# Output projection of the 32 sample rows as plain f32 products on four column sets, with the token tiles taken in another order and expert selection in two parts

### What does this kernel compute?

```python
def token_mixers(...):
    ...
    merged = g[:, :, 0] * y_a + g[:, :, 1] * y_b + g[:, :, 2] * y_m
    return merged @ w_o, sc_new, cv_new, h_new

def hier_moe(x2, w_rg, b_rg, w_re, b_re, w_e_in, w_e_out):
    gp = jax.nn.softmax((x2 @ w_rg) + b_rg)               # 4 groups
    g_w, g_idx = lax.top_k(gp, 1)
    elog = ((x2 @ w_re) + b_re).reshape(T, 4, 8)          # 32 experts
    ep = jax.nn.softmax(elog[jnp.arange(T), g_idx])
    e_w, e_idx = lax.top_k(ep, 2)
    gate = g_w[:, None] * e_w / jnp.sum(e_w)
    # tokens are sorted by expert into blocks, each block goes through its expert's
    # two matrices, (silu(gate) * up) @ w_e_out, and the results are added back
    ...

def decoder_layer(l, x, ...):
    mix, ... = token_mixers(x, ...)
    x = layer_norm(ALPHA * x + mix, ln1_g, ln1_b)
    ffn = hier_moe(x, ...)
    return layer_norm(ALPHA * x + ffn, ln2_g, ln2_b)
```

### What does the change do?

The samples' projection no longer uses the split parts. It multiplies the unsplit `merged` by the unsplit slab in `raw`, once per piece, with the 32 token rows as stationary operand in four column sets of TensorE that each take 128 of the output columns. A slab of `raw` may then be overwritten only after TensorE has used it, so the last four slabs are loaded by `load_used`, each after the products of the slab that it replaces. The tiles of the right half go in the order 3, samples, 2, 1, 0. Selection is done in two parts: tiles 2, 3 and 4 while TensorE works on tile 0, and tiles 0 and 1 at the end. The running sum `before` goes from the last tile to the first. The loads of the first experts' weights move behind the slab loads.

```diff
+SCOL = D // (2 * NQ)
+LN_ORDER = (3, 4, 2, 1, 0)
+EARLY = 2
...
-            stream(S0["M"] + RING + KT, N_M + N_O - RING - KT, 4)
+            stream(S0["M"] + RING + KT, N_M - KT, 4)
...
+            def load_used(pair_):
+
+                b = S0["O"] + RING + pair_
+                sp_.wait_ge(w_free, b + 1)
+                sp_.dma_start(raw[:, b % RING], A["slabs"][b]).then_inc(raw_in[b % RING], 16)
+
+            load_used(0)
             fetch2(2)
+            load_used(1)
+            load_used(2)
+            load_used(3)
             sp_.wait_ge(Z["mg_t"], KT)
             fetch1(0)
             sp_.wait_ge(Z["mg_v"], KT)
+            sp_.wait_ge(w_lo, RING + DENSE)
+            sp_.wait_ge(Z["o_tile"], 2)
+            fetch2(0)
             fetch2(1)
-            sp_.wait_ge(w_lo, RING + DENSE)
-            fetch2(0)
-
-            def store_x1(t):
-                sp_.wait_ge(Z["ln_add"], t + 1)
+
...
+            def project_samples(half, pair_, kq):
+
+                b, k = S0["O"] + 4 * half + pair_, 2 * pair_ + kq
+                for c in range(NQ):
+                    r = nc.tensor.matmul(ps[SAMP * c:SAMP * c + SAMP, 4, half * SCOL:half * SCOL + SCOL], merged[:, k, SEQ:T],
+                                         raw[:, b % RING, kq * 512 + c * SCOL:kq * 512 + c * SCOL + SCOL], start=k == 0, stop=k == KT - 1)
+                return r
+
             for pair_ in range(KT // 2):
                 pe.wait_ge(w_lo, S0["O"] + pair_ + RING + 1)
                 for kq in range(2):
                     pe.wait_ge(Z["mg_v"], 2 * pair_ + kq + 1)
-                    for t in range(TT):
+                    project_samples(0, pair_, kq)
+                    for t in range(TT - 1):
                         r = project(0, pair_, kq, t, t)
                 r.then_inc(w_free, 1)
 
             def project_tile(t):
-                if t == 3:
-                    pe.wait_ge(Z["o_bank"], 2)
+                if t == 0:
+                    pe.wait_ge(Z["o_bank"], 1)
                 for pair_ in range(KT // 2):
-                    if t == 0:
+                    if t == LN_ORDER[0]:
                         pe.wait_ge(w_lo, S0["O"] + 4 + pair_ + RING + 1)
                     for kq in range(2):
-                        r = project(1, pair_, kq, t, (TT + t) % 8)
-                    if t == TT - 1:
+                        r = project(1, pair_, kq, t, (8 - t) % 8)
+                    if t == 0:
                         r.then_inc(w_free, 1)
-                if t < TT - 1:
+                if t:
                     r.then_inc(Z["o_tile"], 1)
...
+            project_tile(3)
+            for pair_ in range(KT // 2):
+                for kq in range(2):
+                    r = project_samples(1, pair_, kq)
+            r.then_inc(Z["o_tile"], 1)
+            project_tile(2)
+            pe.wait_ge(Z["o_bank"], TT - 1)
+            turn_tile(0)
             project_tile(1)
-            project_tile(2)
-            pe.wait_ge(Z["o_bank"], TT)
-            turn_tile(0)
-            project_tile(3)
             turn_tile(1)
             pe.wait_ge(Z["ln_in"], 80)
             logits(0)
             turn_tile(2)
-            project_tile(4)
             logits(1)
-            for t in range(3, TT):
-                turn_tile(t)
-                logits(t - 1)
-            logits(TT - 1, True)
+            logits(2)
+            project_tile(0)
+            turn_tile(3)
+            logits(3)
+            turn_tile(4)
+            logits(4)
...
+            for t in range(TT - 1):
+                row = x1[:, t, 0:512]
+                v.scalar_tensor_tensor(row, row, ALPHA, ps[:, t, :], ALU.mult, ALU.add).then_inc(Z["o_bank"], 1)
+            for t in range(TT - 1):
+                dve.wait_ge(Z["o_bank"], t + 1)
+                c_.done(v.bn_stats(lstat[:, t, 0], x1[:, t, 0:512]))
+            c_.done(v.memset(lg[:, TT - 1], 0.0))
+
+            def norm_tile(i):
...
+                if t < CHUNKS:
+                    v.scalar_tensor_tensor(row, row, ALPHA, ps[0:n, (8 - t) % 8, :], ALU.mult, ALU.add).then_inc(Z["o_bank"], 1)
+                else:
+                    for c in range(NQ):
+                        part_ = x1[0:n, t].rearrange("p (h c j) -> p c h j", h=2, c=NQ)[:, c]
+                        r = v.scalar_tensor_tensor(part_, part_, ALPHA, ps[n * c:n * c + n, 4, 0:2 * SCOL].rearrange("p (h j) -> p h j", h=2),
+                                                   ALU.mult, ALU.add)
+                        if c < NQ - 1:
+                            c_.done(r)
+                    r.then_inc(Z["o_bank"], 1)
+                    c_.sync()
+                dve.wait_ge(Z["o_bank"], TT - 1 + i + 1)
...
+            def choose(a, b, last):
+
+                n_t = b - a
+                rows_ = slice(a, b)
+                bc3 = lambda ap, n_: ap[:, rows_].unsqueeze(2).to_broadcast([P, n_t, n_])
...
+                full = min(b, TT - 1)
+                logits_ = ps[:, 6 if last else 1, 0:TT * (NG + NE)].rearrange("p (t e) -> p t e", t=TT)
+                if b == TT:
+                    c_.done(v.tensor_tensor(lg[0:SAMP, TT - 1], logits_[0:SAMP, TT - 1], br[0:SAMP], ALU.add))
+                do(v.tensor_tensor(lg[:, a:full], logits_[:, a:full], br[:].unsqueeze(1).to_broadcast([P, full - a, NG + NE]), ALU.add))
+                groups, experts = lg[:, rows_, 0:NG], lg[:, rows_, NG:].rearrange("p t (g e) -> p t g e", g=NG)
...
+                r = v.tensor_tensor(Msel[:, rows_], o1[:, rows_], o2[:, rows_], ALU.add)
+                if last:
+                    r.then_inc(Z["r2_v"], 1)
+                else:
+                    do(r)
+                    do(v.tensor_scalar(Msel[:, TT - 1], Msel[:, TT - 1], cst[:, C_VAL:C_VAL + 1], None, ALU.mult))
+
+            for i in range(TT - 1):
+                norm_tile(i)
+            c_.done(v.memset(before[:, TT - 1], 0.0))
...
+            choose(EARLY, TT, False)
+            for t in range(TT - 1, EARLY - 1, -1):
+                do(v.tensor_tensor(before[:, t - 1], before[:, t], Msel[:, t], ALU.add))
+            norm_tile(TT - 1)
+            dve.wait_ge(Z["lg_mm"], 2)
+            choose(0, EARLY, True)
             dve.wait_ge(Z["r2_v"], 1)
-            do(v.tensor_copy(before[:, 1], Msel[:, 0]))
-            for t in range(1, TT):
-                r = v.tensor_tensor(before[:, t + 1], before[:, t], Msel[:, t], ALU.add)
-                if t < TT - 1:
-                    do(r)
-            r.then_inc(Z["r2_v"], 1)
+            do(v.tensor_tensor(before[:, 0], before[:, 1], Msel[:, 1], ALU.add))
+            v.tensor_tensor(before[:, TT], before[:, 0], Msel[:, 0], ALU.add).then_inc(Z["r2_v"], 1)
```

More of the change, by code:

```diff
@@ L560, in _, with store_x1 @@
             sp_.wait_ge(Z["mg_v"], KT)
+            sp_.wait_ge(w_lo, RING + DENSE)
+            sp_.wait_ge(Z["o_tile"], 2)
+            fetch2(0)
             fetch2(1)
-            sp_.wait_ge(w_lo, RING + DENSE)
-            fetch2(0)
-            def store_x1(t):
-                sp_.wait_ge(Z["ln_add"], t + 1)
+            def store_x1(i):
+                t = LN_ORDER[i]
+                sp_.wait_ge(Z["ln_add"], i + 1)
                 n_ = min(T, t * P + P) - t * P
@@ L1014, in project_tile, with turn_tile @@
                         r.then_inc(w_free, 1)
-                if t < TT - 1:
+                if t:
                     r.then_inc(Z["o_tile"], 1)
[L1018 to L1022, removed]
+            def turn_tile(i):
+                t, n = LN_ORDER[i], P if LN_ORDER[i] < CHUNKS else SAMP
+                pe.wait_ge(Z["ln_add"], i + 1)
+                if i >= 2:
+                    pe.wait_ge(Z["tr_a"], i - 1)
@@ L1023, in turn_tile, with logits @@
                 for k in range(KT):
-                    r = nc.tensor.transpose(ps[:, 2 + 2 * (t % 2) + k // 4, (k % 4) * P:(k % 4) * P + P], x1[:, t, k * P:k * P + P],
-                                            ident)
+                    r = nc.tensor.transpose(ps[:, 2 + 2 * (i % 2) + k // 4, (k % 4) * P:(k % 4) * P + n], x1[0:n, t, k * P:k * P + P],
+                                            ident[0:n, 0:n])
                 r.then_inc(Z["tr_mm"], 1)
-            def logits(t, last=False):
-                pe.wait_ge(Z["tr_a"], t + 1)
+            def logits(i):
+                t, n = LN_ORDER[i], P if LN_ORDER[i] < CHUNKS else SAMP
+                pe.wait_ge(Z["tr_a"], i + 1)
@@ L1030, in logits @@
                 for k in range(KT):
-                    r = nc.tensor.matmul(ps[:, 6, t * (NG + NE):(t + 1) * (NG + NE)], x1T[:, t % 2, k], wr[:, k],
+                    r = nc.tensor.matmul(ps[0:n, 1 if t >= EARLY else 6, t * (NG + NE):(t + 1) * (NG + NE)], x1T[:, i % 2, k, 0:n], wr[:, k],
                                          start=k == 0, stop=k == KT - 1)
-                if last:
+                if i in (EARLY, TT - 1):
                     r.then_inc(Z["lg_mm"], 1)
-            project_tile(0)
+            project_tile(3)
```

(89 more changed lines are left out.)

### What does the profiler show before the change?

One profiled execution on the slowest core, in us unless ns is written; L12 is line 12 of the kernel. 1 busy time (PEld: TensorE's weight loads), 2 busy tenths in 40 slices (PEclk: granted clock), 3 DMA queues, 4 the chain that ended last, 5 costly groups with the idle time before them and its releaser, 6 DMA issues.

```text
span 1605.2 us, 34710 instructions
## 1 busy us (share of the span) xinstructions
PE 1488.1 (93%) x14398; PEld 1195.7 (74%) x14398; DVE 696.3 (43%) x1245; ACT 453.1 (28%) x874; POOL 178.4 (11%) x356
## 2 busy tenths in 40 slices
PE   7999999999899999999999979978977887998897
PEld 7999999999888999999988869764543443444442
DVE  5766666676779563223444325464111111111115
ACT  4534544545222452122344333112100000000000
POOL 1100000000000000000000000003433233333320
PEclk9999999999899999999999999988999998999989
DMA  5222445344438332362355462966999999999994
GB/s 202 73 85 87 121 154 158 114 120 152 165 138 296 119 93 82 103 216 82 103 194 210 149 245 79 385 267 240 420 422 421 423 420 423 386 412 419 421 404 175
DMA packets 86850, 368.26 MB, mean 229 GB/s; under 512 B 14296, under 2 KB 37536, under 8 KB 71712
## 3 DMA queue, kind: packets, MB, share of 16 engines
q1 hardware_dynamic: 80576, 357.37, 58.9%
q0 software_dynamic: 6144, 8.95, 1.6%
HBM read 344.81 MB, written 29.31 MB: 233 GB/s over the span
## 4 chain that ended last, share of the span: by engine, by line
PE 73%; DMA 18%; DVE 5%; ACT 2%; issue 1%; SPq 1%; DVEq 0%; POOLq 0%; POOL 0%; ACTq 0%
PE ps L634 36%; DMA arena<-in_w 16%; PE ps L1100 8%; PE ps L778 5%; PE ps L1119 4%; PE ps L992 3%; PE ps L883 3%; PE ps L865 3%; PE ps L729 1%; PE ps L726 1%; PE ps L915 1%; PE ps L894 1%; PE ps L1084 1%; DVE wl L1626 1%; PE ps L719 1%
## 5 line engine op out<-in xcount | busy, mean ns | idle before, releaser
L1100 PE MATMUL ps<-arena,xT 128*32 128x256 f32 x4096 | 257.9, 405 | 63.0 <-DMA arena<-in_w 62.5
L1626 DVE TENSOR_TENSOR wl<-raw,wh 128x1024 fp32r<-128x1024 f32 x151 | 183.4, 1222 | 169.8 <-ACT wh L1179 169.5
L1100 PEld LDWEIGHTS ps<-arena,xT 128*32 128x32 f32 x4096 | 132.4, 115 | 164.5 <-issue 53.4
L634 PE MATMUL ps<-xh,wh 128*128 128x272 f32 x1136 | 243.4, 295 | 4.0 <-DVE wl L1626 2.9
L634 PE MATMUL ps<-xh,wl 128*128 128x272 f32 x1136 | 235.0, 288 | 0.0
L634 PE MATMUL ps<-xl,wh 128*128 128x272 f32 x1136 | 234.3, 288 | 0.0
L634 PEld LDWEIGHTS ps<-xh,wh 128*128 128x128 f32 x1136 | 179.0, 188 | 14.9 <-issue 9.2
L634 PEld LDWEIGHTS ps<-xl,wh 128*128 128x128 f32 x1136 | 178.4, 188 | 0.0
L634 PEld LDWEIGHTS ps<-xh,wl 128*128 128x128 f32 x1136 | 177.5, 189 | 0.0
L1179 ACT ACTIVATE wh<-raw 128x1024 fp32r<-128x1024 f32 x151 | 158.1, 1055 | 38.7 <-PE ps L992 20.8
L2306 DVE TENSOR_TENSOR hbuf<-sg,ps 128x128 f32<-128x128 f32 x64 | 18.4, 288 | 299.4 <-ACT sg L1485 299.4
(11 more groups left out here) (422 smaller groups left out, 2358.6 us busy)
## 6 DMA issues: line engine op xcount, KB each, us to landing
arena<-in_w SPq DMA_DIRECT2D x96, 2048.0 KB, 30.9
raw<-in_slabs SPq DMA_DIRECT2D x151, 512.0 KB, 4.3
bc<-acs_dram SPq DMA_DIRECT2D x16, 512.0 KB, 5.9
hs<-in_h SPq DMA_DIRECT2D x16, 512.0 KB, 5.4
out_h_sample<-hs SPq DMA_DIRECT2D x16, 512.0 KB, 4.3
kv<-in_kT SPq DMA_DIRECT2D x8, 1024.0 KB, 5.0
kv<-in_vc SPq DMA_DIRECT2D x4, 1024.0 KB, 7.9
kvx<-in_vc SPq DMA_DIRECT2D x2, 2048.0 KB, 12.2
```

The source lines that it names most:

```text
L634: r = nc.tensor.matmul(ps[:, 2 * (ub % 2) + half, 0:HT], w[:, s, col], x[:, koff + kk, half * HT:half * HT + HT], start=first and kk == 0 ...
L1100: r = nc.tensor.matmul(ps[QS * c:QS * c + QS, 2, 0:2 * FQ], xT[:, s, kk % 2, kk // 2 * QS:kk // 2 * QS + QS], arena[:, at_:at_ + 2 * FQ], ...
L1626: v.tensor_tensor(wl[:, s], raw[:, s], wh[:, s].bitcast(F32), ALU.subtract).then_inc(w_lo, 1)
```

### How fast was the old version?

| | |
|---|---|
| time, median of 3 runs | 1607.46 us (1606.40 to 1607.77) |
| time of the profiled execution | 1607.38 us |
| its span | 1605.2 us |
| TensorE busy, share of the span | 93% |
| TensorE on the output projection (line 992) | from 999.14 to 1059.2 us |
| first gate and up product of the experts | starts at 1089.05 us |
| DMA share and rate, 1080 to 1090 us | 0.10, 34 GB/s |
| DMA share and rate, 1120 to 1140 us | 1.01, 419 GB/s |
| DMA share and rate, 1200 to 1400 us | 1.00, 419 GB/s |
| TensorE granted clock, 1050 to 1060 and 1080 to 1090 us | 1.00 and 0.50 |

### Faster or slower?

The kernel needs nearly the same time, 0.24% more.

The changed kernel took 1610.83 us (median of 20 runs) beside 1606.72 us for the kernel before (20 runs): a ratio of 1.0024, 95% interval 1.0016 to 1.0032, so slower by about 4 us. Its profiled execution took 1609.96 us with a span of 1607.8 us.

A forecast was written before the change was run, and what follows sets the result against it. The prediction took the path from the projection's start to the first two blocks' products as the bound; 2 us lost at the last norm, 1.3 and 2.3 saved, gave 1605.8 us, 8 in 10 between 1601.8 and 1609.0.

The forecast's parts named there:

- the end moves with the moment at which the first two blocks' gate and up products are done: Whole span: the end follows these products, at 1099.4 us before the change, since the DMA engines are full from there on.
- The 64 plain products: Samples' projection on TensorE: 0.06 to 0.11 us each, 4 to 7 us in all, replacing split products of 11.1 us.
- Selection behind the last tile with its sums: After the last tile's logits: two tiles instead of five take 5.5 us instead of 7.8, a gain of 2.3 us.
- the last norm 2 us later: Last tile's norm on VectorE: starts near 1061.5 instead of 1059.2 us, 2 us lost.
- The first half was to be 3 us shorter: Projection's first half: about 3 us shorter against 4.3 us of late slab loading, so the last split ends near 1030 us.
- VectorE was to be busy from that split to the last norm: VectorE after the last slab's split: left halves, four norms and early selection (about 6 us) without idling; before, 4.6 us idle.
- The logits behind the norm: Behind the last tile's norm: one tile's logits instead of two save about 1.3 us.
- The sum: Path to the first two blocks' products: 2 - 1.3 - 2.3, about 1.5 us less.
- The way in which it was to end slower: Late slab, queued behind 2 MB of expert weights, delays TensorE and VectorE 5 us more than allowed: 1611 us; slower 0.11.

### Why was the prediction wrong?

**The main cause.** The plain products read the unsplit slabs, so the last slab can be loaded only when the first half's products are done, and it comes late. VectorE's order puts 4.9 us of work that was ready (additions and statistics over the left 512 columns of four tiles) behind that slab. All its norms move back (the samples' norm, now second, adds 1.8 us to the third's delay, as it takes 6.1 us instead of 4.3), TensorE runs out of work for 1.14 us ahead of the third tile's transposes, and then works for 10 us at a granted clock of 0.50. With nothing changed but these VectorE rows put ahead of the late slab's split, the ratio to the kernel before fell from 1.0024 to 0.9991 (about 5 us) and the last products ended 60.65 us instead of 66.1 us behind the start of the projection. Loading the last slabs early, into memory of their own, did much the same: ratio 0.9997, products' end at 60.5 us.

**What held.** The prediction said that the end moves with the moment at which the first two blocks' gate and up products are done. That path grew by 5.05 us, from 100.25 to 105.3 us, and the rest of the span stayed within 0.4 us. The 64 plain products were put at 4 to 7 us in place of 11.1; eight groups of four between the wide products took 0.54 us each on average (from one group to the next 3.31 us, less 12 wide products at 0.231), the other 32 in one piece 1.95 us, together 6.2 us. Selection behind the last tile with its sums was to fall from 7.8 to 5.5 us; it took 5.3.

**The step that failed: the last norm 2 us later.** The prediction let the last tile's norm start about 2 us later; it started 6.15 us later (66.2 instead of 60.05 us behind the start of the projection). Three terms were mis-sized or left out.

- The first half was to be 3 us shorter, so that the last slab's split would end about where it had. It was 1.2 us shorter (26.65 instead of 27.9 us), because each group of four plain products among wide ones cost over twice what four cost in one piece (0.54 and 0.24 us). The low part ended 32.9 us behind the start; the prediction's time meant 30.9.
- VectorE was to be busy from that split to the last norm. It waited 2.09 us for the third tile's logits, and was ready for the last norm 65.5 us behind the start instead of 62.4. (The terms that the prediction names for it come to 29.8 us, with the left halves at their 4.9 us; it used 31.5, and the work took 30.5.)
- The clock was not in the sum. Beside the run with VectorE's rows moved, the transposes of the third tile took 1.97 us instead of 1.07, the logits of the second and third tile 4.81 instead of 3.17 (with a wait of 0.48 in it), and the last tile's products 7.22 instead of 5.82. That is 3.9 us, and the wait ahead of them 1.14: together 5.1 of the 5.4 us between the last products' ends of these two kernels. The slow logits are also what VectorE waited for (2.09 us, beside 1.04 in that run).

The prediction took VectorE for what sets the last norm. In the changed kernel it was TensorE: VectorE had finished the early selection and stood 0.71 us idle. It was still VectorE that had set TensorE back, 14 us earlier, at the third tile's transposes. And undoing the clock's fall alone did not help: with the last tile's products spread among the transposes and logits the clock stayed at 1.00 and the products ended 6 us sooner, yet the ratio was 1.0018, since VectorE reached the last norm at 65.4 us.

**The logits behind the norm.** One tile's logits instead of two were to save 1.3 us between the last norm's end and the complete logits. That stretch grew from 5.0 to 5.9 us. The last tile's transposes, ScalarE's copy (a wait of 1.11 us) and the logits now stand in a row; before, the copy ran behind the other tile's logits. And the logits ran at half clock, 3.63 us instead of 1.98.

**The sum.** 6.15 us at the start of the last norm, 1.0 more up to complete logits, 2.5 less for selection and sums, and 0.4 more for the ranking, the gather and the first gate products (these at a clock of 0.60 and 6.02 us, beside 0.63 and 5.69): 5.05 us on the path, beside about 4 us in the runs' times.

**The way in which it was to end slower.** The prediction named the late slab, by a load that queues behind 2 MB of expert weights, and 1611 us. The place was right, the mechanism not, so that the time fits (1610.83 us) is in part luck: the first two of the four loads did take 7.7 and 7.2 us from issue to landing, but the last took 3.84 us, as such loads do elsewhere (4.4 us by the page). Its lateness was enough.

**Why the late load cost more here than in the kernel before.** In the kernel before, the late loads alone cost a ratio of 1.0013, about 2 us. VectorE was just as late there: the third tile's norm ended 52.7 us behind the start of the projection (52.3 in the changed kernel). But TensorE came to that tile's transposes only at 55.6 us. In the changed kernel it had finished the work ahead of them at 51.2 us, with the plain products in place of split ones, and so it waited, and the half clock followed. Early selection also took VectorE's idle time ahead of the last norm (4.66 us with the late loads alone, 0.71 in the changed kernel); that this makes a late load dearer is not shown, since no run had early selection without the plain products. With the slabs late, early selection was about even: with selection back in one part the ratio was 1.0020. The products ended 6 us sooner, and 3.9 us more for logits and 2.6 for selection followed.

**Why a mended kernel is not faster either.** With VectorE's rows moved the path from the start of the projection to the second block's products was 100.26 us, with the kernel before 100.25. TensorE saves 4.9 us by the plain products, but two more tiles' logits (3.2 us) stand ahead of the last products and the slab's wait of 1.9 us stays, and the products end 0.65 us later than before (about 0.4 us of it is not accounted for); the last norm starts another 0.8 us later, behind the early selection, and the logits take 1.4 us more. These use up the 2.5 us that selection saves behind them; the first gate products took 0.4 us less (5.25 us, at a clock of 0.68).

### What carries over to other kernels?

When a change makes an input late, look at what stands behind its use in each engine's queue, not only at the engine that waits for it: here 4.9 us of ready VectorE work behind a late split cost more than TensorE's own wait of 2 us. A gain on one engine can turn another engine's harmless lateness into a wait: here TensorE came to the third tile 4.4 us sooner than in the kernel with the late loads alone, and found VectorE not done. A short wait among narrow products was followed by half of TensorE's clock here (0.50 for 10 us behind 1.14 us of waiting); where a stage turns to transposes and small products, count the stretch at both clock levels.

### What did the runs show of the hardware beyond that?

Four plain f32 products of 128 columns on four column sets took 0.24 us in one piece (1.95 us for 32) but lengthened a run of wide products by 0.54 us on average. The Trainium skill says in "TensorEngine Tiling (Array Packing)" (Tiling Modes, Key Properties) that a change of tiling mode drains the engine, with no time for it; the trace agrees in so far as a group among 128x128 products cost about 0.3 us more than one in a row of its like, and does not show a drain as such. And TensorE's clock differs between executions of unchanged stages: in the seven traces the projection began between 996.28 and 1000.37 us, and in the two compared here the 12 us from 948 us ran at 0.78 and at 1.00.
